# Sparse attention inside an eight-core layer: values as the stationary operand in two parts, exponentials as 256 moving columns, and other banks for scores and turns

## The chip, the cores and the metric

The kernel runs as one launch on the eight cores of one Trainium2 chip. Each core owns 128 of the 1024 query tokens and computes its part of every branch. The metric is the device time of the slowest core in microseconds (us), the median of several runs.

On each core TensorE (PE) multiplies, VectorE (DVE), ScalarE (ACT) and GpSimd (POOL) do everything else, and SyncE (SP) starts the DMAs. PE writes to eight banks of PSUM of 128 x 512 fp32 each. An fp32 number that must keep its precision is held as two fp32r tiles, a "high" (the rounded value) and a "low" (what is left), since PE takes fp32r operands in one pass; a plain fp32 matmul leaves two records in the trace. The stationary operand of a matmul is loaded first, and the moving one streams through it; its columns are the length of the matmul.

## The reference, cut to what matters

One layer: three token mixers on the same normalised input, merged by gates, then an MLP. The change touches the mixer `_nsa` alone. For each of 8 heads it has three branches: compressed keys, a sliding window and selected blocks. The last two are, per block of 128 queries:

```python
s = jnp.einsum('bqgrd,bqgld->bqgrl', qi, k_sel).astype(f32) * scale
s = s + bias_tab[_rel_bucket(dist), g_ix].transpose(0, 1, 2, 4, 3)
p = _masked_softmax(s, (dist >= 0)[:, :, :, None, :])
o_slc = jnp.einsum('bqgrl,bqgld->bqgrd', p.astype(v_sel.dtype), v_sel)
...
o = gi[..., 0:1] * o_cmp + gi[..., 1:2] * o_slc + gi[..., 2:3] * o_win
```

A head has 64 columns. The kernel masks unselected blocks by a large negative number, so a selected head is computed over all 1024 keys (8 tiles of 128), a window head over 640 (5 tiles).

## The kernel before

The stages of a core follow one another on PE: the products of keys, values and decays for all tokens, GLA and compression, `sparse_attention` (about 232 to 347 us), stick-breaking, then the merge and the MLP. A weight matrix comes in *slots* of 256 rows x 512 columns (0.5 MB): SP loads it, ACT or POOL writes the high part (L267, L265), DVE or POOL the low part (L279), and `product_unit` (L302) makes six matmuls of 128 x 512 with it. Those units are the filler between all other PE work; `FILL` says how many of them each step of `sparse_attention` gets.

`sparse_attention` has N = 17 units: the compressed branch of all heads (`cmp`), then four times two window heads and two selected heads. PE's step s computes the scores of unit s (L1565 to L1573, one or two *pieces* of up to 512 columns, each into one of two score banks), runs the product units of the step, turns the exponentials of unit s-1 (L1593, `turn`, up to four 128 x 128 transposes into one bank, in two halves), and multiplies unit s-2 with its values (L1608, `values`, fp32: the turned exponentials `pT` are stationary, 64 columns of `kv` move). The other engines go along in program order:

- DVE in step s: `front(s)` adds the bias table to each piece (L1764) and takes the maximum (L1768), `factor(s-1)` makes gate / sum (L1775, L1777), `add_output(s-2)` adds the head's output to `acc` (L1814). In step 1 `cmp_normal` stands ahead of `front` (L1781 to L1787), in step 2 `choose` behind it (which blocks each query selects).
- ACT: `taken` copies each turned half out of the bank (L1697), the exponential of unit s (L1725), the highs of the slots.
- SP and POOL see nothing of the steps; they work through the slots.

The order on each engine is written out by hand; semaphores tie the engines together. A step of PE reads:

```python
if 2 < s < N:
    scores(s)
for x_ in todo[:1] if s == N else todo:
    product_unit(pe, *x_, hH, hL)
...
if 1 <= s <= N:
    turn(turn_of[s - 1, 0])
if s >= 2:
    values(s - 2)
if 1 <= s <= N:
    turn(turn_of[s - 1, 1])
```

After the last step come the first scores of stick-breaking (`stick_scores`, L1843) and its sums (L1908), which wait for DVE's softplus (L2007 to L2019).

Of the kernel before, what the change touches and what calls it, by code (L numbers as in the profile page):

```python
# [13 lines left out]
P = 128  # L14
ALU = mybir.AluOpType
ACT = mybir.ActivationFunctionType
F32 = mybir.dt.float32
# [63 lines left out]
def build(nc, x, w, out):  # L81
    ctx = ExitStack()
    with ctx:
# [1365 lines left out]
        def sparse_attention(block, output_low, queries_low):  # L1449
            sB = [at(f"sB{i}", x, [P, S]) for i, x in enumerate((X + 53, X + 83))]  # L1450
            pT = [at(f"pT{i}", X + 57 + 4 * i, [P, 8, P]) for i in range(2)]
# [8 lines left out]
            SCORES, TURN, OUT = (4, 5), 6, 7  # L1460

            grev = at("grev", X + 87.1875, [P, 24])
            g_turned, g_ok = sem("d_g_turned"), sem("d_gates")
# [14 lines left out]
            for u, (kind, h) in enumerate(units):  # L1478
# [6 lines left out]
            last_turn = {u: turn_of[u, 1] for u in range(N)}  # L1485

            LAST_TABLE_USE = {h: units.index(("slc", h)) for h in range(NH)}

            ex_ok, qp_ok = sem("d_expand"), sem("d_q_and_pen")
            SECOND_HALF = units.index(("slc", NH // 2 - 1)) + 1  # L1490
            scores_full, added, max_ok, pre_exp, exp_out, cmp_p, pen_ok = (
                sem("d_" + n) for n in ("scores", "added", "rowmax", "cmp_biased", "exp", "cmp_p", "pen"))
            t_full, t_out, pv, o_out = (sem("d_" + n) for n in ("turned", "turn_out", "pv", "o_out"))
            o_turned = sem("d_o_turned")
# [3 lines left out]
            FILL = [4, 4, 3, 3] + [2] * (N - 2)  # L1498
# [14 lines left out]
            lows_here = {N: highs[N - 1], N + 1: highs[N] + highs[N + 1]}  # L1513
            by_vector = lows_here[N] + lows_here[N + 1]
# [28 lines left out]
            def _(pe):  # L1543
                pe.wait_ge(ex_in, 16)

                def scores(u):
                    kind, h = units[u]
                    for n in range(first_piece[u], first_piece[u + 1]):
                        _, a, m = pieces[n]
                        b = bank[SCORES[n % 2]]  # L1550
                        if n >= 2:
                            pe.wait_ge(added, n - 1)
# [23 lines left out]
                def turn(n):  # L1576
                    u, a, m = turns[n]
                    b = bank[TURN]
                    if n:
                        pe.wait_ge(t_out, n)  # L1580
                    else:
                        pe.wait_ge(g_ok, 1)
                    if u == "pen":
                        pe.wait_ge(pen_ok, 1)
                        last = pe.transpose(b[0:NSEL, 0:P], pen[:, :], const("ident"))
                    elif units[u][0] == "cmp":
                        pe.wait_ge(cmp_p, 1)
# [8 lines left out]
                def values(u):  # L1596
                    kind, h = units[u]
                    pe.wait_ge(t_out, last_turn[u] + 1)
                    if u:
                        pe.wait_ge(o_out, u)  # L1600
                    if kind == "cmp":
                        for h in range(NH):
                            last = pe.matmul(bank[OUT][:, h * ND:(h + 1) * ND], pT[u % 2][0:NCMP, h, :], vcn[:, :], start=True, stop=True)
                    else:
                        t0, n, c0 = (WT0, NWT, KV_VW) if kind == "win" else (0, NT, KV_VS)
                        dst = bank[OUT][:, (u % 8) * ND:(u % 8 + 1) * ND]
                        for i in range(n):
                            last = pe.matmul(dst, pT[u % 2][:, i, :], kv[:, t0 + i, c0:c0 + ND], start=(i == 0), stop=(i == n - 1))  # L1608
                    last.then_inc(pv, 1)

                for s in range(N + 2):
                    todo = steps[s]
                    if s == N + 1:
                        values(N - 1)
# [3 lines left out]
                        for u in range(2):  # L1618
                            stick_scores(pe, u, z_full)
                        for x_ in todo:  # L1620
                            product_unit(pe, *x_, hH, hL)
                        continue
                    if s == 0:
# [3 lines left out]
                        pe.matmul(bank[TURN][:, 0:24], const("flip"), gatef[:, :], start=True, stop=True).then_inc(g_turned, 1)  # L1627
# [3 lines left out]
                    if s == 1:  # L1631
                        scores(s)
                        for x_ in todo:
                            product_unit(pe, *x_, hH, hL)
# [4 lines left out]
                    if s == 3:  # L1639
# [3 lines left out]
                        for x_ in todo[2:]:  # L1643
                            product_unit(pe, *x_, hH, hL)
                        todo = []
# [767 lines left out]
```

## Time and profile before

| | us |
|---|---|
| median of 3 runs (lowest, highest) | 519.59 (517.17, 587.41) |
| the profiled execution's own time | 518.22 |
| its span (first to last instruction, slowest core) | 516.4 |
| spans of the eight cores | 512.4 to 516.4 |
| PE busy in the span | 505.2 |
| DVE, ACT, POOL busy | 353.8, 314.4, 92.9 |

The span is that of core 1, and all rows below are of that core. The time of an execution is the span and some 1.8 us around it. Busy times are shares of a span with stages of different limits; what a change in one stage is worth has to be read in that stage.

### The profile page before, as it was taken

To read this page: it belongs to the slowest core of one execution; us is meant where nothing else is said; L and a number is where in the kernel's file an instruction comes from. 1 tells how busy PE (TensorE), PEld (TensorE's weight loads), DVE (VectorE), ACT (ScalarE), POOL (GpSimd) and SP (SyncE) were. 2 spreads that over 40 slices of the span, in tenths; PEclk is the share of its full clock that TensorE was granted. 3 is DMA by queue.
4 is the path that set the end of the run, shared out by engine and by line. 5 is a ranking of instruction groups with operands and counts; after the bars stand their busy time and mean duration, and the time that the engine had idled before them with its cause. 6 is when DMAs were issued, how large, how long until landed. Compare 5 with 4: busy or idle time off the path is not lost.

```text
span 516.4 us, 6986 instructions; the slowest of 8 cores (512.4 to 516.4 us)
## 1 busy us (share of the span) xinstructions
PE 505.2 (98%) x2625; PEld 419.6 (81%) x2625; DVE 353.8 (69%) x460; ACT 314.4 (61%) x452; POOL 92.9 (18%) x50
## 2 busy tenths in 40 slices
PE   7999999979999999999999999999999999999997
PEld 4998876867888888778888888888987787888885
DVE  3876799667433703837554465669898889998993
ACT  3946896668310232441263448797998579988880
POOL 1000000000004536656533027900000000000000
PEclk9999999989999999999999999999999999999999
DMA  8970846886624121352061329979989999999951
GB/s 224 325 246 4 203 164 191 229 270 190 204 82 111 64 83 42 89 161 81 1 193 53 83 67 239 284 197 316 323 245 328 333 336 331 310 339 334 319 182 41
DMA packets 30461, 100.89 MB, mean 195 GB/s; under 512 B 5643, under 2 KB 5899, under 8 KB 30428
## 3 DMA queue, kind: packets, MB, share of 16 engines
q1 hardware_dynamic: 30428, 100.45, 62.8%
q8 instruction: 21, 0.34, 0.3%
q14 instruction: 12, 0.10, 0.1%
HBM read 98.79 MB, written 0.60 MB: 192 GB/s over the span
## 4 chain that ended last, share of the span: by engine, by line
PE 83%; ACT 6%; DVE 5%; DMA 4%; issue 2%; SPq 0%; ACTq 0%; DVEq 0%
PE bank L302 62%; PE bank L1608 4%; ACT wh L267 2%; PE bank L1593 2%; DMA xt<-xt 2%; DMA w<-nsa_wk 2%; PE bank L318 1%; PE bank L1202 1%; PE bank L1565 1%; DVE wl L279 1%; PE bank L1843 1%; PE bank L642 1%; PE bank L1569 1%; PE bank L644 1%; PE bank L1925 1%
## 5 line engine op out<-in xcount | busy, mean ns | idle before, releaser
L279 DVE TENSOR_TENSOR wl<-stage,wh 128x1024 fp32r<-128x1024 f32 (+1 forms) x129 | 151.9, 1215 | 31.2 <-ACT wh L267 30.7
L267 ACT CAST wh<-stage 128x1024 fp32r<-128x1024 f32 (+1 forms) x140 | 141.5, 1047 | 37.3 <-PE bank L302 37.2
L302 PE MATMUL bank<-wh,hH 128*128 128x512 f32 (+2 forms) x272 | 106.4, 391 | 2.4 <-DVE hL L942 1.4
L302 PE MATMUL bank<-wh,hL 128*128 128x512 f32 (+2 forms) x272 | 102.7, 378 | 0.0
L302 PE MATMUL bank<-wl,hH 128*128 128x512 f32 (+2 forms) x272 | 102.7, 378 | 0.0
L279 POOL TENSOR_TENSOR wl<-stage,wh 128x1024 fp32r<-128x1024 f32 x26 | 62.5, 2416 | 31.3 <-ACT wh L267 30.1
L265 POOL TENSOR_TENSOR wh<-stage,one 128x1024 fp32r<-128x1024 f32 x15 | 28.4, 1896 | 210.5 <-PE bank L302 210.5
L302 PEld LDWEIGHTS bank<-wh,hH 128*128 128x128 f32 x272 | 51.5, 189 | 15.1 <-DVE wl L279 2.7
L302 PEld LDWEIGHTS bank<-wl,hH 128*128 128x128 f32 x272 | 51.3, 189 | 9.0
L302 PEld LDWEIGHTS bank<-wh,hL 128*128 128x128 f32 x272 | 51.5, 189 | 7.6 <-issue 0.2
L302 PE MATMUL bank<-hH,wh 128*128 128x512 f32 x128 | 51.4, 402 | 0.4 <-DVE wl L279 0.4
L302 PE MATMUL bank<-hH,wl 128*128 128x512 f32 x128 | 50.0, 391 | 0.0
L302 PE MATMUL bank<-hL,wh 128*128 128x512 f32 x128 | 49.9, 390 | 0.0
L1697 ACT COPY pT<-bank 128x512 f32<-128x512 f32 (+2 forms) x34 | 17.3, 509 | 47.9 <-PE bank L1593 40.2
L302 PEld LDWEIGHTS bank<-hH,wh 128*128 128x128 f32 x128 | 24.0, 188 | 5.9 <-DVE wl L279 0.9
L302 PEld LDWEIGHTS bank<-hH,wl 128*128 128x128 f32 x128 | 24.0, 188 | 5.2
L302 PEld LDWEIGHTS bank<-hL,wh 128*128 128x128 f32 x128 | 24.1, 188 | 4.5
L1764 DVE TENSOR_TENSOR sB<-bank,table 128x512 f32<-128x512 f32 (+1 forms) x32 | 17.4, 584 | 12.9 <-PE bank L1569 6.4
L302 PE MATMUL bank<-wh,h2H 128*128 128x512 f32 x64 | 26.0, 406 | 0.1
L302 PE MATMUL bank<-wl,h2H 128*128 128x512 f32 x64 | 25.1, 391 | 0.0
L302 PE MATMUL bank<-wh,uH 128*128 128x512 f32 x64 | 25.0, 391 | 0.0
L1608 PE MATMUL bank<-kv,pT 128*128 128x64 f32 x208 | 25.0, 271 | 0.0
(326 smaller groups left out, 857.0 us busy)
## 6 DMA issues: line engine op xcount, KB each, us to landing
stage<-w_up SPq DMA_DIRECT2D x32, 512.0 KB, 17.3
stage<-w_down SPq DMA_DIRECT2D x32, 512.0 KB, 18.7
stage<-w_mg SPq DMA_DIRECT2D x24, 512.0 KB, 6.4
stage<-w_gv SPq DMA_DIRECT2D x8, 512.0 KB, 11.4
stage<-w_gk SPq DMA_DIRECT2D x8, 512.0 KB, 5.3
stage<-w_sk SPq DMA_DIRECT2D x8, 512.0 KB, 3.5
stage<-w_sv SPq DMA_DIRECT2D x8, 512.0 KB, 3.3
table<-bias_rev SPq DMA_DIRECT2D x8, 512.0 KB, 5.2
```

Source lines behind the costliest of these rows:

```text
L265: ins = eng.tensor_tensor(dst, src, with_dim(with_dim(one[:, 0], 1, 2), 2, n), ALU.mult)
L267: ins = eng.copy(dst, src)
L279: eng.tensor_tensor(WL[x_.part][:, :, 0:n], staged(x_), WH[x_.part][:, :, 0:n].bitcast(F32), ALU.subtract).then_inc(w_low[x_.part], 1)
L302: last = pe.matmul(dst, lhs, rhs, start=(j == 0 and n == 0), stop=(j == g.nslots - 1 and n == 5))
L318: last = pe.matmul(bank[b][:, :], x32[:, 2 * j + kk, :], staged(x_)[:, kk, :], start=(j == 0 and kk == 0), stop=(j == g.nslots - 1 and kk ...
L642: pe.matmul(bank[7][:, cols], blkS[i][:, 4 * c + m, :], w1H[n % 2][:, m, :], start=(c == 0 and m == 0), stop=(c == CHUNKS - 1 and m == 3))
L644: last = pe.matmul(bank[7][0:64, cols], blkS[i][:, 4 * c + m, 0:64], w1L[n % 2][:, m, :], start=False, stop=(c == CHUNKS - 1 and m == 3), ...
L1202: last = pe.matmul(bank[7][:, hs], ktok[t % 2][:, hs], gv[:, t, hs], start=False, stop=True, skip_group_check=True)
L1593: last = pe.transpose(b[:, i * P:(i + 1) * P], sB[u % 2][:, (a + i) * P:(a + i + 1) * P], const("ident"))
L1608: last = pe.matmul(dst, pT[u % 2][:, i, :], kv[:, t0 + i, c0:c0 + ND], start=(i == 0), stop=(i == n - 1))
L1697: act.copy(pT[u % 2][0:k, a:a + m, :], b[0:k, 0:m * P].rearrange("p (j c) -> p j c", j=m)).then_inc(t_out, 1)
L1764: dve.tensor_tensor(sB[u % 2][:, a * P:(a + m) * P], bank[SCORES[n % 2]][:, 0:m * P], table[h % 2][:, (t0 + a) * P:(t0 + a + m) * P], ALU. ...
```

## The change

**Values.** Behind the projections, ACT and DVE split the window's and the selected branch's values into high and low, side by side in `kvR` (128 columns per key tile). ACT copies the turned exponentials as fp32r highs, DVE subtracts (`turn_low`) to get their lows, so that `pT` holds 256 columns per key tile. One matmul per key tile now has `kvR` as stationary and the 256 columns as moving operand. The sum, [128, 256], holds the output transposed in four quadrants. DVE adds the two column halves (`sum_output`, a reduction over strided columns of PSUM into `oT`), PE brings it back (`back`, an fp32 matmul of `oT` with two stacked identities of 64, which adds the row halves), and `add_output` reads that. `values` runs in two halves, each behind its own half of the turn.

**Banks.** There are two turn banks instead of one, and one score bank instead of two: the second piece of a unit waits until DVE has added the first, and is placed behind a product unit (in step 1 behind two).

**Smaller edits.** FILL begins 4, 4, 2, 5 instead of 4, 4, 3, 3; the lows of two slots move from DVE's step N to POOL; `factor` multiplies by a `tensor_scalar` (new L1817) instead of a `tensor_tensor`; ACT's first high of a step goes ahead of the second `taken`; in the last step the product units stand ahead of the values, and the last `back` between the first two `stick_scores`.

```diff
-            SCORES, TURN, OUT = (4, 5), 6, 7
+            SCORES, TURN, OUT = 4, (6, 5), 7
...
-            FILL = [4, 4, 3, 3] + [2] * (N - 2)
+            FILL = [4, 4, 2, 5] + [2] * (N - 2)
...
-            lows_here = {N: highs[N - 1], N + 1: highs[N] + highs[N + 1]}
-            by_vector = lows_here[N] + lows_here[N + 1]
+            by_vector = highs[N] + highs[N + 1]
+            lows_here = {N + 1: by_vector}
...
-                        if n >= 2:
-                            pe.wait_ge(added, n - 1)
+                        if n:
+                            pe.wait_ge(added, n)
...
-                            last = pe.matmul(dst, pT[u % 2][:, i, :], kv[:, t0 + i, c0:c0 + ND], start=(i == 0), stop=(i == n - 1))
+                    pe.wait_ge(t_low, lows_until[turn_of[u, n]] + 1)
+                    if n == 0:
                         pe.wait_ge(o_out, u)
...
+                    for i in range(m):
+                        last = pe.matmul(bank[OUT][:, 0:2 * P], kvR[:, t0 + a + i, c0:c0 + 2 * ND],
+                                         pT[n][:, i, :, :].rearrange("p e c -> p (e c)"), start=(a + i == 0), stop=(a + i == nk - 1))
...
+                def back(u):
+                    pe.wait_ge(o_sum, u)
+                    pe.matmul(bank[OUT][:, 2 * P + (u % 4) * ND:2 * P + (u % 4 + 1) * ND], oT[:, :], two_idents[:, :],
+                              start=True, stop=True).then_inc(o_back, 1)
...
                     if 2 < s < N:
                         scores(s)
-                    for x_ in todo[:1] if s == N else todo:
+                    if 2 < s < N:
+                        values(s - 2, 0)
+                    for x_ in todo[:1]:
                         product_unit(pe, *x_, hH, hL)
...
-                    if 1 <= s <= N:
-                        turn(turn_of[s - 1, 0])
-                    if s >= 2:
-                        values(s - 2)
...
+                    if 1 < s < N:
+                        scores(s, 1)
+                    turn(turn_of[s - 1, 0])
+                    values(s - 2, 1)
+                    for x_ in todo[1:2] if s == N else todo[1:]:
+                        product_unit(pe, *x_, hH, hL)
+                    turn(turn_of[s - 1, 1])
+                    if s > 2:
+                        back(s - 2)
...
-                    link(dve.tensor_tensor(share[:, n:n + 1], rowsum[:, n:n + 1], grev[:, g:g + 1], ALU.mult))
+                    link(dve.tensor_scalar(share[:, n:n + 1], rowsum[:, n:n + 1], grev[:, g:g + 1], None, ALU.mult))
...
+                def sum_output(u):
+                    dve.wait_ge(pv, 2 * u + 1)
+                    if u > 1:
+                        dve.wait_ge(o_back, u - 1)
+                    dve.tensor_reduce(oT[:, :], bank[OUT][:, 0:2 * P].rearrange("p (e c) -> p c e", e=2), AX.X, ALU.add).then_inc(o_sum, 1)
...
                     if 2 <= s <= N:
                         factor(s - 1)
-                    if s >= 2:
+                    if s > 2:
+                        sum_output(s - 2)
+                        if s <= N:
+                            turn_low(s - 1, 0)
+                    if s > 2:
                         add_output(s - 2)
+                    if 2 <= s <= N:
+                        turn_low(s - 1, 1)
```

How this moves instructions is seen at three places. The first is PE in step 1, from the last filler of step 0 to the turn of the compressed branch (`kwH`, `kwL`: window keys; `qS`: queries; `wh`, `wl`, `hH`, `hL`: highs and lows of a slot and of the input; `sB`: exponentials). Before:

```order
L302 MATMUL bank<-wl_71,hH 128x512
L1565 MATMUL bank<-kwH,qS 128x512
L1571 MATMUL bank<-kwL,qS 128x512
L1573 MATMUL bank<-windowb,identb 128x512
L1565 MATMUL bank<-kwH,qS 128x128
L1571 MATMUL bank<-kwL,qS 128x128
L302 MATMUL bank<-wh_72,hH 128x512
...
L1589 MATMUL bank<-cst,sB_2404 63x128 x4
```

And now:

```order
L302 MATMUL bank<-wl_71,hH 128x512
L1572 MATMUL bank<-kwH,qS 128x512
L1578 MATMUL bank<-kwL,qS 128x512
L1580 MATMUL bank<-windowb,identb 128x512
L302 MATMUL bank<-wh_72,hH 128x512
...
L1572 MATMUL bank<-kwH,qS 128x128
L1578 MATMUL bank<-kwL,qS 128x128
...
L1598 MATMUL bank<-cst,sB_2404 63x128 x4
```

The second piece (128 columns) has moved behind 12 of the 24 filler matmuls of the step.

The second place is PE in step 7, in which a selected head's scores come first (`ksH`, `ksL`: selected keys; `qP`: queries with the penalty of unselected blocks). Before:

```order
L1565 MATMUL bank<-ksH,qS 128x512
L1569 MATMUL bank<-ksL,qP 128x512
...
L302 MATMUL bank<-wh_68,hH 128x512
...
L1593 MATMUL bank<-cst,sB_2404 128x128 x4
L1608 MATMUL bank<-kv,pT_2407 128x64 x5
L1593 MATMUL bank<-cst,sB_2404 128x128
```

And now:

```order
L1572 MATMUL bank<-ksH,qS 128x512
L1576 MATMUL bank<-ksL,qP 128x512
L1619 MATMUL bank<-pT_2406,kvR 128x256 x4
...
L1572 MATMUL bank<-ksH,qS 128x512
L1576 MATMUL bank<-ksL,qP 128x512
L1602 MATMUL bank<-cst,sB_2404 128x128 x4
L1619 MATMUL bank<-pT_2407,kvR 128x256
...
L1602 MATMUL bank<-cst,sB_2404 128x128
L1625 MATMUL bank<-two_idents,oT 128x64
```

The four values of the first half stand behind the first piece, one product unit behind them (left out), then the second piece, the first turn, the last value, the other product unit (left out), the second turn, and `back`, which was not there.

The third place is DVE in the same step. Before:

```order
L1764 TENSOR_TENSOR sB_2405<-bank,table_128 128x512 x2
L1768 TENSOR_REDUCE small_2416<-sB_2405 128x1
L1775 RECIPROCAL small_2417<-small_2417 128x1
L1777 TENSOR_TENSOR small_2418<-small_2417,grev 128x1
L1814 SCALAR_TENSOR_TENSOR acc<-bank,small_2418,acc 128x64
```

And now:

```order
L1804 TENSOR_TENSOR sB_2405<-bank,table_128 128x512 x2
L1808 TENSOR_REDUCE small_2420<-sB_2405 128x1
L1815 RECIPROCAL small_2421<-small_2421 128x1
L1817 TENSOR_SCALAR small_2422<-small_2421,grev 128x1
L1860 TENSOR_REDUCE oT<-bank 128x128
L1848 TENSOR_TENSOR pT_2406<-bank,pT_2406 128x4x128
L1871 SCALAR_TENSOR_TENSOR acc<-bank,small_2422,acc 128x64
L1848 TENSOR_TENSOR pT_2407<-bank,pT_2407 128x128
```

The sum of unit 5 (L1860), for which `back` waits, stands behind both adds, the maximum and the factor of the step; one low stands between it and `add_output`.

## Rows read from the trace of the kernel before

**Rows 1.** The page, busy time by engine (share, instructions).

```profile
PE 505.2 (98%) x2625; PEld 419.6 (81%) x2625; DVE 353.8 (69%) x460; ACT 314.4 (61%) x452; POOL 92.9 (18%) x50
```

**Rows 2.** What PE waited for: total us, times, longest.

```profile
PE bank L642 <- DVE w1L L1065: 3.1, 1, 3.1
...
PE bank L1593 <- ACT pT L1697: 0.2, 1, 0.2
```

**Rows 3.** The chain that ended last: start, us, what.

```profile
105.00 1.24 DVE w1L L1065
...
286.54 1.06 PE bank L1608 x10
...
292.15 1.73 PE bank L1608 x16
293.88 0.44 PE bank L1593 x4
...
438.16 10.91 PE bank L302 x48
```

**Rows 4.** PE's timeline, first and behind the last of 16 fp32r 128x256 matmuls.

```profile
137.46 0.28 PE L642 MATMUL bank<-w1H,blkS 128*128 128x256 f32 x1
...
139.32 0.40 PE L302 MATMUL bank<-hH,wh 128*128 128x512 f32 x1
```

**Rows 5.** PE's timeline in step 1 and in step 8.

```profile
237.32 0.39 PE L1565 MATMUL bank<-kwH,qS 128*128 128x512 f32 x1
...
282.69 0.40 PE L1565 MATMUL bank<-ksH,qS 128*128 128x512 f32 x1
...
283.17 0.40 PE L302 MATMUL bank<-wh,hH 128*128 128x512 f32 x1
```

**Rows 6.** DVE's timeline, steps 1, 2 and 8; in brackets the idle time before.

```profile
240.10 1.08 DVE L1785 TENSOR_REDUCE impp<-sB 128x63 f32<-128x504 f32 x1
...
242.80 0.87 DVE L1764 TENSOR_TENSOR sB<-bank,table 128x512 f32<-128x512 f32 x2
...
250.29 0.42 DVE L1801 TENSOR_REDUCE pen<-gt 128x16 f32<-128x256 f32 x1
...
282.99 1.29 DVE L1764 TENSOR_TENSOR sB<-bank,table 128x512 f32<-128x512 f32 x2 [0.35 <-PE bank L1569]
284.32 1.22 DVE L1768 TENSOR_REDUCE small<-sB 128x1 f32<-128x1024 f32 x1
285.45 0.15 DVE L1775 RECIPROCAL small<-small 128x1 f32<-128x1 f32 x1
...
287.70 0.28 DVE L1814 SCALAR_TENSOR_TENSOR acc<-bank,small,acc 128x64 f32<-128x64 f32 x1 [1.90 <-PE bank L1608]
```

**Rows 7.** A low made from PSUM in the MLP, by line: ns min/median/max.

```profile
L2304 DVE TENSOR_TENSOR uL<-bank,uH x8: 682/687/693, 436.2 to 504.3; 128x512 fp32r<-128x512 f32 x8
```

**Rows 8.** The handover to stick-breaking: DVE's timeline, then PE's.

```profile
342.71 4.62 DVE L279 TENSOR_TENSOR wl<-stage,wh 128x1024 fp32r<-128x1024 f32 x4
...
349.15 0.69 DVE L2019 TENSOR_TENSOR sspL<-ssp,sspH 128x512 fp32r<-128x512 f32 x1
...
342.31 2.00 PE L1843 MATMUL bank<-sqT,sk 128*128 128x128 f32 x16
...
352.12 0.39 PE L1908 MATMUL bank<-sspH,striR 128*128 128x512 f32 x1
```

**Rows 9.** The old factor by line: ns min/median/max.

```profile
L1777 DVE TENSOR_TENSOR small<-small,grev x16: 159/159/2070, 251.2 to 335.4; 128x1 f32<-128x1 f32 x16
```

**Rows 10.** Timeline of POOL and DVE at 208 us.

```profile
208.40 1.90 POOL L265 TENSOR_TENSOR wh<-stage,one 128x1024 fp32r<-128x1024 f32 x1 [2.54 <-PE bank L302]
...
208.56 1.76 DVE L451 TENSOR_SCALAR stat<-stat 128x4 f32<-128x4 f32 x1
```

**Rows 11.** PE's timeline behind its longest wait.

```profile
106.28 0.45 PE L642 MATMUL bank<-w1H,blkS 128*128 128x256 f32 x1 [3.06 <-DVE w1L L1065]
```

**Rows 12.** Stretch behind that wait: us, PE, PEld, DVE, ACT, POOL busy, PEclk, DMA.

```profile
106.00:110.00 4.00, 3.72 (x13) 3.32 (x14) 3.93 (x7) 4.00 (x6) 0.00 (x0) 0.57 0.69 231
```

More of the change, by code:

```diff
@@ L1485, in sparse_attention @@
             last_turn = {u: turn_of[u, 1] for u in range(N)}
+            split_turns = [n for n, (u, _, _) in enumerate(turns) if u != "pen" and units[u][0] != "cmp"]
+            lows_until = [sum(m < n for m in split_turns) for n in range(len(turns) + 1)]
             LAST_TABLE_USE = {h: units.index(("slc", h)) for h in range(NH)}
-            ex_ok, qp_ok = sem("d_expand"), sem("d_q_and_pen")
+            expand_gates_values, qp_ok = sem("d_expand_gates_values"), sem("d_q_and_pen")
             SECOND_HALF = units.index(("slc", NH // 2 - 1)) + 1
-            scores_full, added, max_ok, pre_exp, exp_out, cmp_p, pen_ok = (
-                sem("d_" + n) for n in ("scores", "added", "rowmax", "cmp_biased", "exp", "cmp_p", "pen"))
+            scores_full, added, max_ok, exp_out, cmp_p_and_pen = (
+                sem("d_" + n) for n in ("scores", "added", "rowmax", "exp", "cmp_p_and_pen"))
             t_full, t_out, pv, o_out = (sem("d_" + n) for n in ("turned", "turn_out", "pv", "o_out"))
+            t_low, o_sum, o_back = (sem("d_" + n) for n in ("turn_low", "o_sum", "o_back"))
             o_turned = sem("d_o_turned")
@@ L1613, in _ @@
                     if s == N + 1:
-                        values(N - 1)
+                        for x_ in todo:
+                            product_unit(pe, *x_, hH, hL)
+                        values(N - 1, 0)
+                        values(N - 1, 1)
                         for i in range(4):
@@ L1617, in _ @@
                         pe.wait_ge(q_ok, 1)
[L1618 to L1621, printed above, removed]
+                        stick_scores(pe, 0, z_full)
+                        back(N - 1)
+                        stick_scores(pe, 1, z_full)
                         continue
@@ L1626, in _ @@
                         scores(s)
-                        pe.matmul(bank[TURN][:, 0:24], const("flip"), gatef[:, :], start=True, stop=True).then_inc(g_turned, 1)
+                        pe.matmul(bank[TURN[0]][:, 0:24], const("flip"), gatef[:, :], start=True, stop=True).then_inc(g_turned, 1)
                         for x_ in todo[1:]:
@@ L1689, in taken @@
                     act.wait_ge(t_full, n + 1)
-                    b = bank[TURN]
+                    b = bank[TURN[n % 2]]
                     if u == "pen":
@@ L1726, in _ @@
                                            accum_out=rowsum[:, s % 4:s % 4 + 1]).then_inc(exp_out, 1)
+                    for s_ in highs[s][:1]:
+                        high(act, s_)
                     if 1 <= s <= N:
@@ L1731, in _ @@
                         high_halves(1)
+                    if s == 0:
+                        value_high(KV_KW, KV_VW, WT0)
+                        value_high(KV_KS, KV_VS, 0)
                     for g, i in ends[s]:
                         product_out(g, i)
-                    for s_ in highs[s]:
+                    for s_ in highs[s][1:]:
                         high(act, s_)
@@ L1822, in _ @@
                         front(s)
+                    if s == 0:
+                        link(dve.tensor_tensor(two_idents[:, :], const("ident")[:, 0:ND], const("ident")[:, ND:2 * ND], ALU.add))
+                    if s == 1:
+                        value_low(1, KV_KW, KV_VW, WT0)
                     if s == 2:
+                        turn_low(1, 0)
+                        add_output(0)
                         choose()
```

127 lines of the change are left out of this document (76 added, 51 removed).

## Prediction

> **What bounds the kernel now.** I read the page's busy times first: PE is busy 505.2 of 516.4 us [rows 1]. Then the list of what PE waited for: its longest wait is 3.1 us, at 106 us, and the list ends with the one wait of the sparse stage, 0.2 us [rows 2]. So from 110 us to the end PE has no gap to close: it is bound by its own work, and the product units stand in every step as cover for the other engines. An edit in the sparse stage is then worth two things: the PE work that it takes away or adds, one to one, and the waits of PE that it makes. The second are read from PE's and DVE's timelines, since the change puts a DVE operation between two PE operations of the same step (`sum_output`, then `back`).
>
> I count against the profiled execution, 518.22 us (span 516.4 and 1.8 around it). The median of the three runs, 519.59, lies 1.4 above it.
>
> **PE's work.** Removed: the values of eight window heads, 1.06 us each (10 records, five tiles), and of eight selected ones, 1.73 each (16 records) [rows 3], 8 x 2.79 = 22.3 us. Added: as many tiles, 104, each one fp32r matmul with 256 moving columns. Sixteen of that shape run from 137.46 to 139.32, 0.1165 us each [rows 4], so 12.1 us. Added too: 16 `back`, an fp32 matmul of 128x64, two records at 1.06/10, 0.21 us, so 3.4 us. Net **-6.8 us**. The weight loads are no extra term in these pitches, as each row is from a run of matmuls with its own loads.
>
> **Step 1: the one score bank.** The second piece of unit 1 may start only when DVE has added the first. DVE has `cmp_normal` ahead of that add: the first add starts at 242.80 [rows 6] and, 0.69 us long by a like operation [rows 7], releases PE at about 243.5. PE is there early: first piece at 237.32 [rows 5], 0.70 long by its three matmuls, two units at 1.364 (48 matmuls in 10.91 us [rows 3], six to a unit), so 240.75. PE waits **+2.75 us**, with the turns and all later work behind it. Nothing covers it: the other two units of the step stand behind the waiting piece. `cmp_normal` waits for nothing on PE, so it doesn't move.
>
> **The later steps: `back` behind DVE's front.** `back(s-2)` ends PE's step s and waits for `sum_output(s-2)`, which on DVE stands behind both adds, the maximum and the factor of the step. With a selected head in front (steps 3, 4, 7, 8, 11, 12, 15, 16), from the end of the second piece on PE: to the start of DVE's add 0.30 (a piece ends at 282.69 [rows 5], the add starts at 282.99 [rows 6]); add to maximum 0.72 (0.69 [rows 7] and a gap of 0.03); maximum to factor 1.13 (284.32 to 285.45 [rows 6]); reciprocal, factor and two gaps 0.39 (0.15 [rows 6], 0.16 [rows 9]); the sum itself, s; DVE to PE 0.05 (105.00 + 1.24 [rows 3] to 106.28 [rows 11]). That is 2.59 + s. PE has in the meantime: four transposes 0.44 [rows 3], a value matmul 0.12, a unit 1.36, then one transpose 0.11 or four 0.44: 2.04 in the first selected step of a pair (3, 7, 11, 15), 2.37 in the second. So PE waits 0.55 + s and 0.22 + s.
>
> The sum's price is not in the trace. It makes 128 numbers of 256 that lie 128 apart in PSUM. The nearest rows: 256 elements in line took 0.42, and 504 in strides 1.08 [rows 6]; with the 0.15 that a short operation costs, the latter is 1.84 ns an element, 0.62 for 256. I take 0.62, as the reduction is strided, and keep 0.42 as the lower end. [...] A wait of 1.17 and of 0.84, four times each, makes **+8.0 us** (6.4 with s = 0.42). The window steps have no such wait: their add is of 128 columns and their maximum of 640, while PE has four value matmuls in place of one, 2.4 to 2.7 us against about 1.75 + s.
>
> **The step behind.** The first half of the values waits for `add_output` of the unit before. On DVE a `turn_low` (0.69 [rows 7]) stands between the sum and `add_output` (0.28 [rows 6]), so with gaps it ends 1.06 behind the sum; PE has `back` and the next first piece in that time, 0.26 + 0.47 (282.69 to 283.17 [rows 5]) or, where a window follows, 0.26 + 0.70. Waits: 0.33 four times and 0.10 three times (step 17 has a unit there), **+1.6 us** (1.2 to 1.8). These two waits would be gone if `back` stood a unit later; as it stands, two filler units a step don't cover both.
>
> **Small terms.** In two steps (9, 13) ACT's high goes ahead of the second `taken`, by which `turn_low`, the next add and the second piece come later: 0.3 each, **+0.6** (0 to 1.2). DVE's added work is 32 lows at up to 0.69 and 15 sums, and DVE is idle for 1.9 us in a step like 8 [rows 6], so none of it is a term by itself. The two lows that move to POOL, the value highs on ACT in step 0 and the penalty (`choose`, one unit further on) are costed at nothing: PE's fillers of the steps hide them; without that cover the penalty would cost up to 1.
>
> **Handover.** In step 18 the values now come behind the units, and `add_output(16)` behind `back`. Before, DVE starts its four lows at 342.71 and ends the softplus at 349.84, 7.13 us [rows 8], and PE needs it at 352.12, 9.81 after the end of the values at 342.31. Of those 9.81, two units (2.73) now lie ahead; with the last `back` and its wait (0.3) PE has 7.35. DVE starts the lows 1.76 after the values (0.30, the sum 0.62, `back` 0.26, then 0.30 and 0.28), and is done at 8.9. **+1.5 us** (0 to 2).
>
> Sum: -6.8 + 2.75 + 8.0 + 1.6 + 0.6 + 1.5 = +7.65, so 518.2 + 7.65 = **526 us**, against the median 519.59 some 1.2% slower. The bounds of its terms: 6.4, 1.2, 0, 0 give 521.8; 8.0, 1.8, 1.2, 2 and 1 for the penalty give 528.2. I keep 522 to 529 as its own range.
>
> **Rivals.**
> (a) *DVE stays under PE's cover.* If DVE's chain were 1.2 us shorter than I count, or as much more PE work lay under it, `back` and the values would not wait and the handover would shrink: 518.2 - 6.8 + 2.75 + 0.6 = 514.8 us. For it: a sum as cheap as the 0.28 of `add_output` gives 0.34 of the 1.2, and DVE has idle time in every step before. Against it: that idle time lies behind the factor, which is where the sum begins, and 2.59 is from rows, with 2.04 on the other side.
> (b) *Slower: the factor stays shut out by POOL.* The old factor, one number per partition, has a median of 0.16 us but up to 2.07 [rows 9]; and a small `tensor_scalar` that began just behind a POOL operation ended with it, 1.76 us [rows 10]. If the new factor is held in the same way, the hold is now on the path to `back`: some five late steps with POOL at work, 0.9 to 1.9 each, on top of waits that are there, +5: 531 us. It decides wherever a POOL operation runs at the factor of a selected step, and exceeds 0.3. Against it: the held `tensor_scalar` has four numbers a partition. [...]
> (c) *The clock falls in step 1.* Behind the 3.06 us idle at 106.28 [rows 11] the granted clock was 0.57 over 106 to 110 [rows 12], partly at its level of 1.2 GHz, a loss of 4 x 0.43 = 1.7 us. The wait of 2.75 is nearly as long: 527.7 us.
>
> **How the numbers follow.** The forecast has 0.62, (a) 0.15, (b) 0.12, (c) 0.08, the rest 0.03. The predicted time is 526. A change of 2% (509.2 and 530.0) is about what a measurement of this kernel can tell from no change. Slower than that: most of (b), and what unknown waits add to the forecast and (c), 0.15; faster 0.02; within 0.83. The range is 514.5 to 531: the upper end takes in (b), the lower (a), whose mechanism turns the sign.
>
> **What would show it.** In the profile of the changed kernel: values of 0.47 or so for four matmuls in place of 1.06 and 1.73; in the list of what PE waited for a wait of about 2.7 for L1804 at 241 us, eight waits of some 1 us at L1625 for L1860, seven of 0.1 to 0.3 at L1619 for L1871, one of 1.5 at the stick-breaking sums for the softplus; L1860 at 0.6 us; L1817 without long ones. I would be wrong if `back` finds its sum ready (L1860 much under 0.4, or DVE's front faster than its rows), if PE's 256-column matmuls don't keep their pitch with a new stationary tile each, or if SP's loads, which are gated by used slots, came later by more than the shift of the units.

## The result and the profile after

The changed kernel takes 527.72 us (median of 5 runs, 526.54 to 564.53) against 519.59. The ratio is 1.0165, 95% interval 1.0119 to 1.021; it leaves out executions in which cores of one die had a lower clock than the others, as those of 544.60 and 564.53 us. The kernel has become slower by 1.2 to 2.1%. Its profiled execution took 527.53 us, with a span of 525.7 on core 7 and 521.0 to 525.7 over the cores; all rows below are of core 7 unless another is named.

The page's first part answers to [rows 1]: PE has 72 records fewer (104 for the values in place of 208, and 32 for `back`), and still counts as busy 1.7 us longer. Busy time takes in the modelled end of the matmul ahead of each wait, and matmuls at a lower clock, so it doesn't show what PE's work came to.

```profile
PE 506.9 (96%) x2553; PEld 414.0 (79%) x2553; DVE 370.2 (70%) x509; ACT 316.7 (60%) x454; POOL 98.0 (19%) x52
```

What PE waited for (total us, times, longest), to be set beside [rows 2], where the sparse stage had 0.2 us:

```profile
PE bank L1625 <- DVE oT L1860: 5.0, 8, 0.8
...
PE bank L1572 <- DVE sB L1804: 2.8, 2, 2.6
PE bank L1979 <- DVE sspL L2090: 1.9, 2, 1.3
```

Eight waits at `back` (L1625) for the sum, one long one at the second piece of step 1 (L1572), two at the sums of stick-breaking (L1979): the places that were forecast, but for the second of these two. The list takes the modelled end of the matmul ahead, so it understates a wait behind short matmuls; sizes are better read from the spacing of records. PE's timeline, in step 1, step 3 and the start of step 4, step 6, step 7, then at the second sums of stick-breaking (the columns are those of [rows 5]):

```profile
236.23 0.39 PE L1572 MATMUL bank<-kwH,qS 128*128 128x512 f32 x1
...
239.45 0.39 PE L302 MATMUL bank<-wl,hH 128*128 128x512 f32 x1
242.39 0.48 PE L1572 MATMUL bank<-kwH,qS 128*128 128x128 f32 x1 [2.55 <-DVE sB L1804]
...
260.31 0.63 PE L1619 MATMUL bank<-pT,kvR 128*128 128x256 f32 x4
260.78 0.40 PE L302 MATMUL bank<-wh,hH 128*128 128x512 f32 x1
...
262.40 0.40 PE L1576 MATMUL bank<-ksL,qP 80*128 80x512 f32 x1
262.63 0.60 PE L1602 MATMUL bank<-cst,sB 128*128 128x128 f32 x4
262.99 0.36 PE L1619 MATMUL bank<-pT,kvR 128*128 128x256 f32 x1
263.19 0.40 PE L302 MATMUL bank<-wh,hH 128*128 128x512 f32 x1
...
264.58 0.27 PE L1602 MATMUL bank<-cst,sB 128*128 128x128 f32 x1
265.61 0.43 PE L1625 MATMUL bank<-two_idents,oT 128*128 128x64 f32 x2 [0.76 <-DVE oT L1860]
265.85 0.48 PE L1572 MATMUL bank<-ksH,qS 128*128 128x512 f32 x1
266.17 0.39 PE L1576 MATMUL bank<-ksL,qP 80*128 80x512 f32 x1
266.51 0.71 PE L1619 MATMUL bank<-pT,kvR 128*128 128x256 f32 x4
267.06 0.40 PE L302 MATMUL bank<-wh,hH 128*128 128x512 f32 x1
...
283.09 0.33 PE L1625 MATMUL bank<-two_idents,oT 128*128 128x64 f32 x2
283.23 0.48 PE L1572 MATMUL bank<-ksH,qS 128*128 128x512 f32 x1
...
288.22 0.28 PE L1602 MATMUL bank<-cst,sB 128*128 128x128 f32 x1
289.27 0.43 PE L1625 MATMUL bank<-two_idents,oT 128*128 128x64 f32 x2 [0.77 <-DVE oT L1860]
...
364.99 0.39 PE L1989 MATMUL bank<-sspL,sstrictR 128*128 128x512 f32 x1
365.89 0.50 PE L1979 MATMUL bank<-sspH,striR 128*128 128x512 f32 x1 [0.52 <-DVE sspL L2090]
```

DVE's timeline of step 3 shows what `back` at 265.61 waits for: maximum, reciprocal, factor, and only then the sum.

```profile
262.83 0.69 DVE L1804 TENSOR_TENSOR sB<-bank,table 128x512 f32<-128x512 f32 x1 [1.53 <-PE bank L1576]
263.56 1.22 DVE L1808 TENSOR_REDUCE small<-sB 128x1 f32<-128x1024 f32 x1
264.69 0.15 DVE L1815 RECIPROCAL small<-small 128x1 f32<-128x1 f32 x1
264.88 0.21 DVE L1817 TENSOR_SCALAR small<-small,grev 128x1 f32<-128x1 f32 x1
265.13 0.42 DVE L1860 TENSOR_REDUCE oT<-bank 128x128 f32<-128x256 f32 x1
265.47 0.68 DVE L1848 TENSOR_TENSOR pT<-bank,pT 128x512 fp32r<-128x512 f32 x1
266.08 0.28 DVE L1871 SCALAR_TENSOR_TENSOR acc<-bank,small,acc 128x64 f32<-128x64 f32 x1
```

By line (ns min/median/max), the two DVE operations whose price was open:

```profile
L1860 DVE TENSOR_REDUCE oT<-bank x16: 424/425/426, 265.1 to 352.1; 128x128 f32<-128x256 f32 x16
```

```profile
L1817 DVE TENSOR_SCALAR small<-small,grev x16: 212/214/216, 258.0 to 347.0; 128x1 f32<-128x1 f32 x16
```

Last, the granted clock (PEclk, third from the right) behind the wait of step 1, on core 7 and on core 1:

```profile
242.00:250.00 8.00, 7.61 (x26) 5.99 (x27) 1.85 (x4) 0.98 (x2) 1.55 (x1) 0.58 0.21 66
```

```profile
242.00:250.00 8.00, 7.12 (x41) 5.82 (x41) 3.74 (x8) 2.15 (x5) 3.67 (x2) 1.00 0.22 68
```

PE had been idle for 2.6 us on both. Core 7, with a granted clock of 0.58, then ran mostly at the 1.2 GHz level; core 1, with 1.00, stayed at 2.4.

**The stretch.** From the first scores of step 1 to the first sums of stick-breaking, PE does the same product units in both kernels (258 matmuls on L302), so this length is a yardstick free of everything ahead and behind. Before, it is 114.8 us on every core (237.32 to 352.12 on core 1 [rows 5, 8]). After, it is 121.4 on cores 1 and 4, about 123 on cores 0, 2, 3, 5 and 6, and 124.4 on core 7. The differences lie wholly between step 1 and step 3 (20.7, 22.2 to 22.3, 23.6 us). One loss lies behind the stretch: from its end on, every core needed 164.2 to 164.4 us before and 165.1 to 165.6 after. On core 7 that is the wait at the second sums (365.89 in the lines above), 0.9 us with the matmul behind it, and the kernel before had none there.

### The profile page after: what moved, and what is told of

The parts are those of the page before. It is cut to its first block, busy times and chain, and to the rows that moved or that the text cites. A ratio compares the mean times of both kernels' runs of the same rounds, so it can differ in the third digit from the quotient of the medians.

```text
span 525.7 us, 6915 instructions; the slowest of 8 cores (521.0 to 525.7 us)
## 1 busy us (share of the span) xinstructions
PE 506.9 (96%) x2553; PEld 414.0 (79%) x2553; DVE 370.2 (70%) x509; ACT 316.7 (60%) x454; POOL 98.0 (19%) x52
## 4 chain that ended last, share of the span: by engine, by line
PE 76%; DVE 12%; ACT 6%; DMA 3%; issue 3%; SPq 0%; ACTq 0%; DVEq 0%
PE bank L302 57%; PE bank L1619 2%; DVE wl L279 2%; ACT wh L267 2%; DVE small L1808 2%; DMA w<-nsa_wk 2%; DMA xt<-xt 1%; PE bank L1572 1%; DVE sB L1804 1%; PE bank L318 1%; PE bank L1202 1%; PE bank L1602 1%; PE bank L1625 1%; PE bank L642 1%; PE bank L1576 1%
## 5 line engine op out<-in xcount | busy, mean ns | idle before, releaser
L279 DVE TENSOR_TENSOR wl<-stage,wh 128x1024 fp32r<-128x1024 f32 (+1 forms) x127 | 149.6, 1216 | 30.6 <-ACT wh L267 30.0
L302 PE MATMUL bank<-wh,hH 128*128 128x512 f32 (+2 forms) x272 | 107.2, 394 | 0.8 <-DVE hL L949 0.5
L302 PE MATMUL bank<-wh,hL 128*128 128x512 f32 (+2 forms) x272 | 103.7, 381 | 0.0
L302 PE MATMUL bank<-wl,hH 128*128 128x512 f32 (+2 forms) x272 | 103.6, 381 | 0.0
L279 POOL TENSOR_TENSOR wl<-stage,wh 128x1024 fp32r<-128x1024 f32 x28 | 67.3, 2412 | 35.7 <-ACT wh L267 34.5
L302 PEld LDWEIGHTS bank<-wh,hH 128*128 128x128 f32 x272 | 52.1, 191 | 13.0 <-DVE wl L279 2.2
L302 PEld LDWEIGHTS bank<-wl,hH 128*128 128x128 f32 x272 | 51.8, 190 | 9.2
L302 PEld LDWEIGHTS bank<-wh,hL 128*128 128x128 f32 x272 | 52.0, 191 | 6.8 <-issue 0.2
L302 PE MATMUL bank<-hH,wh 128*128 128x512 f32 x128 | 51.5, 402 | 0.4 <-DVE wl L279 0.4
L302 PE MATMUL bank<-hH,wl 128*128 128x512 f32 x128 | 50.0, 391 | 0.0
L302 PE MATMUL bank<-hL,wh 128*128 128x512 f32 x128 | 50.0, 390 | 0.0
L1804 DVE TENSOR_TENSOR sB<-bank,table 128x512 f32<-128x512 f32 (+1 forms) x32 | 18.8, 588 | 27.2 <-PE bank L1576 14.4
L1729 ACT CAST pT<-bank 128x512 fp32r<-128x512 f32 (+1 forms) x32 | 16.1, 503 | 36.3 <-PE bank L1602 36.3
L302 PEld LDWEIGHTS bank<-hH,wh 128*128 128x128 f32 x128 | 24.0, 188 | 6.0 <-DVE wl L279 0.9
L302 PEld LDWEIGHTS bank<-hH,wl 128*128 128x128 f32 x128 | 24.0, 188 | 5.2
L302 PEld LDWEIGHTS bank<-hL,wh 128*128 128x128 f32 x128 | 24.1, 188 | 4.5
L302 PE MATMUL bank<-wh,h2H 128*128 128x512 f32 x64 | 25.9, 405 | 0.1
L302 PE MATMUL bank<-wh,uH 128*128 128x512 f32 x64 | 25.0, 391 | 0.0
L302 PE MATMUL bank<-wl,h2H 128*128 128x512 f32 x64 | 25.0, 391 | 0.0
L302 PE MATMUL bank<-wh,h2L 128*128 128x512 f32 x64 | 24.9, 390 | 0.0
```

The source lines that it names most:

```text
L279: eng.tensor_tensor(WL[x_.part][:, :, 0:n], staged(x_), WH[x_.part][:, :, 0:n].bitcast(F32), ALU.subtract).then_inc(w_low[x_.part], 1)
L302: last = pe.matmul(dst, lhs, rhs, start=(j == 0 and n == 0), stop=(j == g.nslots - 1 and n == 5))
L1729: act.copy(pT[half][:, 0:m, 0, :], src).then_inc(t_out, 1)
L1804: dve.tensor_tensor(sB[u % 2][:, a * P:(a + m) * P], bank[SCORES][:, 0:m * P], table[h % 2][:, (t0 + a) * P:(t0 + a + m) * P], ALU.add).th ...
```

## The experiments

They ran on two chips, on which cores 0 to 3 show a clock of 0.8 to 0.9 from 430 to 500 us in the MLP (profiles of late_piece, changed_again, sum_first, both_mended and both_mended_again); for the kernel before the same cores have 0.93 to 0.98 as the mean of whole executions. Totals are therefore set only against the runs of before in the same group, and the mechanism is read from the stretch, where its lower end is that of cores with a clock of 1.00 unless said otherwise. Medians in us; a ratio without an interval is that of the medians.

| run | median (lowest to highest) | before in its group | ratio | stretch |
|---|---|---|---|---|
| late_piece | 532.32 (531.62 to 534.72) | 529.00 | 1.006 | 118.9, all cores |
| back_later | 531.11 (530.19 to 532.03) | 529.00 | 1.004 | 117.3 to 120.3 |
| old_factor | 541.27 (540.70 to 542.29) | 529.00 | 1.023 | 126.9 to 128.5 |
| both | 527.59 (526.21 to 532.13) | 529.00 | 0.997 | 113.6, all cores |
| changed_again | 536.04 (534.86 to 538.43) | 529.21 | 1.013 | 121.3 to 124.3 |
| sum_first | 542.87 (541.93 to 570.42) | 529.21 | 1.027 (1.019 to 1.035) | 127.7 to 130.8 |
| old_banks | 544.51 (543.57 to 546.71) | 529.21 | 1.029 | 129.7 to 132.8 |
| both_mended | 525.35 (524.49 to 527.23) | 529.21 | 0.993 | 111.1, all cores |
| sum_then_low | 545.28 (543.33 to 557.86) | 536.59 | 1.016 | 123.2 to 124.9 |
| values_behind_unit | 542.34 (541.54 to 552.06) | 536.59 | 1.011 | 120.3 to 122.7 |
| both_mended_again | 532.32 (530.99 to 534.72) | 536.59 | 0.992 | 111.1, all cores |

**changed_again** gives the yardstick on the chip of most other runs.

> The changed kernel as it is, for a comparison on the same chip as the others of this group. From the first scores of step 1 to the first sums of stick-breaking (the stretch, below) it took 121.5 us on cores without a fall of the clock and 123 to 124.4 on the others, against 114.8 before; the whole 1.0165 of before. Both theories expect this again, 1.012 to 1.021.

It repeated: 121.3 on four cores, 122.9 on three and 124.3 on one, and other cores than before were the long ones.

**late_piece** takes away the wait of step 1 alone:

```diff
-                        for x_ in todo[:2]:
-                            product_unit(pe, *x_, hH, hL)
-                        scores(s, 1)
-                        for x_ in todo[2:]:
+                        for x_ in todo:
                             product_unit(pe, *x_, hH, hL)
+                        scores(s, 1)
                         turn(turn_of[0, 0])
```

> The changed kernel with one move: in step 1 the second score piece stands behind all four product units instead of two. Theory A (PE waits there for DVE's first add, 2.6 us, and the idle time costs some cores the clock for another 1.5 to 2.9 us, the slowest ones among them): PE reaches the piece 6.1 us after the first one, when the add has ended; the wait at L1804 falls from 2.6 to under 0.3, no core shows a granted clock under 1 behind it, and the time falls from 527.7 to about 523 (522 to 524.5). Rival: the chain cmp_normal, adds, maximum and exponential of unit 1 is what step 2 waits for anyway; then the wait turns up again at the turns of step 2 and the time stays at 526 to 528.

The long wait is gone; of the list of PE's waits on core 0 one row is left for that line (its DVE lines lie two higher):

```profile
PE bank L1572 <- DVE sB L1802: 0.2, 1, 0.2
```

All eight cores need 18.1 to 18.2 us from step 1 to step 3, and the clock of core 7 in the window above is 1.00. The wait cost 2.6, and the fall of the clock another 0, 1.6 or 2.9, core by core. Against before the total fell from 1.013 in changed_again to 1.006, some 3.5 us. Theory A holds; the rival falls.

**back_later** moves `back` and `add_output` a step on and joins the halves of the values (PE's step, the DVE part is named in the expectation):

```diff
-                    if 2 < s < N:
-                        values(s - 2, 0)
                     for x_ in todo[:1]:
                         product_unit(pe, *x_, hH, hL)
-                    if s == N:
-                        values(s - 2, 0)
+                    if s > 3:
+                        back(s - 3)
...
                     turn(turn_of[s - 1, 0])
+                    if s > 2:
+                        values(s - 2, 0)
                     values(s - 2, 1)
...
                     turn(turn_of[s - 1, 1])
-                    if s > 2:
-                        back(s - 2)
```

> The changed kernel with back moved one step on: back(s-3) stands behind the first product unit of step s, both halves of the values behind the first turn, and add_output(s-3) on DVE between the two adds of the step. Theory A (back waits because sum_output stands behind DVE's front of the same step): the eight waits at back, 6.4 us by the spacing of PE's records, and the short ones ahead of the values, about 1, are gone; step 1 is as it was; 527.7 becomes about 520.5 (519 to 522). Rival: the chain through turn, ACT's copy, the low and the values is as tight as back was; the waits move to the values or to the second score piece, and the time stays above 524.5.

Half right. No wait at `back` is left, but the stretch fell by 4.1 us, not 7. PE's timeline (core 1) shows where the rest went:

```profile
292.37 0.33 PE L1572 MATMUL bank<-kwH,qS 128*128 128x128 f32 x1 [0.96 <-DVE sB L1803]
...
315.14 0.33 PE L1572 MATMUL bank<-kwH,qS 128*128 128x128 f32 x1 [0.96 <-DVE sB L1803]
...
332.08 0.50 PE L1572 MATMUL bank<-ksH,qS 128*128 128x512 f32 x1 [0.32 <-DVE sB L1803]
339.01 1.17 PE L1619 MATMUL bank<-pT,kvR 128*128 128x256 f32 x8 [1.32 <-DVE acc L1872]
```

**both** joins the two and sets one of the four lows of the last step ahead of the last sum.

> The first two moves together, and one of DVE's four lows of the last step ahead of the last sum. Theory A (the change saves PE work, and three waits on DVE eat it): 527.7 less 2.6 for step 1, 1.5 to 2.9 for the clock, 7 for back and the values, 1.2 for the softplus: about 515 (513.5 to 517), under the kernel before. Rival (values of 256 columns save too little, or ACT and DVE have become the bound of a step): 519 or more.

The stretch is 113.6: under the 114.8 of before, but the gain is 1 us and not 4, for the same four waits stand in it. **both_mended** takes them away by two moves:

```diff
-                    for s_ in highs[s][:1]:
-                        high(act, s_)
                     if 1 <= s <= N:
                         taken(turn_of[s - 1, 1])
...
+                    if s == N:
+                        add_output(s - 3)
                     if 2 <= s <= N:
                         factor(s - 1)
```

> The kernel of both moves (second piece of step 1 behind four units, back one step on, one low ahead of the last sum), whose stretch was 113.6 us, with two more moves: ACT's highs of a step again behind the second copy, and in step 17 DVE's add_output ahead of the factor. Theory A: the two waits of 0.95 at the second piece in steps 9 and 13 come from ACT's high, the one of 1.32 at the values of step 17 from DVE's factor that waits for the exponential; all three go: 110.4 (109.8 to 111.2), 4 us under the kernel before, ratio 0.985 to 0.995. Rival: the copies weren't what came late, or the highs now come late for the units of the steps that follow: above 112.5.

The stretch is 111.1, 3.7 us under that of before, and from its start through stick-breaking PE's longest waits are now those of this list (core 4):

```profile
PE bank L1982 <- DVE sspL L2093: 0.9, 2, 0.7
...
PE bank L302 <- POOL wl L279: 0.8, 1, 0.8
```

So ACT's high ahead of the second copy did cost 0.96 in steps 9 and 13 once nothing else was later. The rival's late highs show at most as the 0.8: a low of POOL, which waits for ACT's high, comes late in step 13. Of the 0.9, 0.2 ends the stretch; the 0.7 is the wait at the second sums, behind the stretch, so about 1 us of the 3.7 is given back there. **both_mended_again** repeats it.

> The kernel both_mended as it was, in five rounds for an interval. Its stretch, 3.7 us under that of the kernel before, and no more idle time of PE over 1 us in it: ratio to before 0.993 (0.988 to 0.997). If the gain of the stretch were given back later (loads, ACT), 0.998 to 1.004.

The ratio of the medians was 0.993 in one group and 0.992 in the other; in the second, the slowest of its runs, 534.72, lies under the fastest of before, 535.78. These totals hold the low clock of cores 0 to 3 in either kernel; that less time is needed in the sparse stage itself rests on the stretch, 111.0 to 111.2 on all 16 cores of the two runs' profiles against 114.8.

**old_factor** undoes the `tensor_scalar`.

```diff
-link(dve.tensor_scalar(share[:, n:n + 1], rowsum[:, n:n + 1], grev[:, g:g + 1], None, ALU.mult))
+link(dve.tensor_tensor(share[:, n:n + 1], rowsum[:, n:n + 1], grev[:, g:g + 1], ALU.mult))
```

> The changed kernel with the factor as a tensor_tensor of two SBUF inputs again, as it was before the change. Theory A (beside a POOL operation this form is held until that operation ends, and the factor now stands ahead of the sum that back waits for): some of the 16 factors take 0.9 to 2 us instead of 0.21, those in steps with a selected head lengthen the wait at back one to one: 3 to 5 us in all, 531 to 533. Rival: POOL's operations don't fall on these factors any more, or the holds lie in window steps, which have cover: 527 to 528.5.

The factor by line (core 0) and, on DVE's timeline of core 1, one of its holds with the sum behind it:

```profile
L1817 DVE TENSOR_TENSOR small<-small,grev x16: 159/160/2002, 257.8 to 352.2; 128x1 f32<-128x1 f32 x16
```

```profile
329.67 2.01 DVE L1817 TENSOR_TENSOR small<-small,grev 128x1 f32<-128x1 f32 x1
331.71 0.42 DVE L1860 TENSOR_REDUCE oT<-bank 128x128 f32<-128x256 f32 x1
```

The hold ends with an operation of POOL (L279, 329.28 to 331.66). On every core five of the 16 factors took 0.6 to 2.0 us. The stretch from step 3 on grew by 5.5 us on six cores, a little over theory A's 3 to 5, and by 3.9 on two. Without this edit the change would have come out slower by 2.3%.

**sum_first** and **sum_then_low** ask whether DVE's order alone is at fault. In the first, the sum stands between adds and maximum and `add_output` ahead of the factor:

```diff
+                    if u > 2:
+                        sum_output(u - 2)
                     dve.wait_ge(added, first_piece[u + 1])
...
+                    if 2 < s < N:
+                        add_output(s - 2)
                     if 2 <= s <= N:
                         factor(s - 1)
```

> The changed kernel with DVE's order alone changed: sum_output stands between the adds and the maximum, add_output ahead of the factor; PE's order stays. Theory A (back waits because the sum stands behind the maximum and the factor, 1.13 + 0.39 us): back is reached by PE 2.0 us behind the second piece and the sum ends 1.5 behind it, so the eight waits (6.4 us by PE's spacing) go, some 0.2 to 0.5 us before the values are left; the stretch falls from 121.5 to about 115.5 on cores without a fall of the clock. Rival: the maximum and the exponential, now 0.4 later, are as late; the waits move to the turns or to the second piece and the stretch stays above 119.

Theory A fell here. The waits at `back` went, and 14 longer ones came at the values (core 0):

```profile
PE bank L1619 <- DVE pT L1850: 10.9, 14, 0.9
```

`add_output` waits for `back`, which ends PE's step, and the low behind it is what PE's next step begins with. In the second run the low stays ahead:

> The changed kernel with sum_output on DVE between the adds and the maximum and nothing else moved (the low stays ahead of add_output, which in the run sum_first stood behind it). Theory B, formed after that run (as long as PE ends a step with back and begins the next with values, the low and add_output of one step must both end within back and one score piece; DVE's order only chooses which of them is late): no wait at back, but the values wait for add_output, which ends 3.9 us behind the second piece while PE is there after 2.7 to 3.6: 1.1 four times, 0.6 three times, 0.2 and 0.7 in window steps, 7 to 10 us in place of the 7 removed; the stretch 120 to 125 (121.3 for the changed kernel). Theory A alone (only the place of the sum matters): 115 to 117.

```profile
PE bank L1619 <- DVE acc L1873: 5.3, 10, 0.8
PE bank L1572 <- DVE sB L1804: 4.0, 4, 2.6
```

Ten waits for `add_output` in place of eight for the sum, 123.2 as theory B has it. Neither of the two orders on DVE mended this; `back` a step on in PE's order did.

**old_banks** sets two score banks and one turn bank back (SCORES (4, 5), one turn bank 6, the waits to match).

> The changed kernel with two score banks and one turn bank, as before the change; order of all engines as changed. Theory A (the wait of step 1 is the price of the single score bank, but the second turn bank is what keeps the second turn from waiting for the low of the first, which stands behind the sum on DVE): step 1 loses its 2.6 us and no core loses its clock there, but in each later step the second turn waits for the sum and 0.68 more: 5 to 9 us more in all; the stretch 123 to 129. Rival (the single score bank costs more than the second turn bank gives): the stretch comes out under 121.

Step 1 to step 3 fell to 18.3 us on all cores, and the stretch rose to 129.7 at least. Here the clock was at 0.95 to 0.98 from 255 to 355 us on every core, so 1.6 to 5 us of it are the clock's, by an estimate from that share of 100 us; what is left, about 128, is as foreseen. One of the 14 waits on PE's timeline (core 1), at the second turn. The trace names no releaser for it; DVE's low of the first turn, for which the edit makes the second turn wait, ended at 267.94:

```profile
268.05 0.63 PE L1602 MATMUL bank<-cst,sB 128*128 128x128 f32 x4 [1.53 <-issue]
```

With lows made by DVE, the second turn bank is worth far more (100.7 us from step 3 on against 111.4, 1.6 of it the clock's) than the second score bank (2.6 and what the clock adds).

**values_behind_unit** is a test of a small term: both_mended with the values behind the second unit.

> The kernel both_mended (stretch 111.1) with both halves of the values behind the second product unit of the step instead of behind the turn. The values take 0.1165 us a tile and some 0.09 once a group; theory C: the 0.09 is what the transposes ahead leave unhidden of the first weight load, and behind the long matmuls of a unit it is gone: 15 groups, -1.3 us, stretch 109.8 (109.3 to 110.3). Rival: the 0.09 belongs to every change of shape, or the later values make the sum late: 111 or more.

The sum, now behind later values, came late for everything after it, and the stretch grew by 9.2 us: the rival's second half. At first sight theory C's term is gone: five values take 0.68 us behind the turn in both_mended (262.24 to 262.92, core 4), and 0.60 behind the unit here (core 5). First both_mended:

```profile
261.88 0.60 PE L1602 MATMUL bank<-cst,sB 128*128 128x128 f32 x4
262.24 0.84 PE L1619 MATMUL bank<-pT,kvR 128*128 128x256 f32 x5
262.92 0.40 PE L302 MATMUL bank<-wh,hH 128*128 128x512 f32 x1
```

Then this run:

```profile
263.19 0.60 PE L1602 MATMUL bank<-cst,sB 128*128 128x128 f32 x4
263.55 0.47 PE L302 MATMUL bank<-wh,hH 128*128 128x512 f32 x1
263.86 0.39 PE L302 MATMUL bank<-wh,hL 128*128 128x512 f32 x1
...
265.01 0.76 PE L1619 MATMUL bank<-pT,kvR 128*128 128x256 f32 x5
265.61 0.60 PE L1602 MATMUL bank<-cst,sB 128*128 128x128 f32 x4
```

But in both runs the four transposes take 0.36 from start to start, not 0.44 [rows 3], and what follows them takes 0.08 more: in both_mended the first value, here the first matmul of the unit, 0.31 in place of 0.23. The 0.08 moved with the place behind the turn; it is a shift between two records and no work of the values. Counted as in the next section, PE's work in the stretch is 108.0 us in both_mended and 108.1 here. Theory C falls.

## Why the prediction came out where it did

The time came out 1.7 us above the forecast. The mechanism was right: PE's work fell as forecast, and the losses stand at step 1, at `back` behind a selected head's front and at the handover. That the time came so near is partly luck: the forecast's terms were 1.1 us too high for the stretch, and two losses that it left out, the fall of the clock and a second wait at the handover, made up for that.

To part PE's work from its waits, each time between the starts of two PE operations in the stretch is set against the shortest one between the same operations, with the same one ahead, in any of these runs; what exceeds that by more than 0.04 us is called a wait. On core 1, at a clock of 1.00 with either kernel, the stretch of 114.8 us holds 0.4 of waits before, and that of 121.4 holds 13.9 after.

- **PE's work**: -6.8 forecast; 114.4 less 107.5, -6.9 found. A tile of the values costs its 0.12 behind a turn: from 262.63 to 263.19 stand four transposes and one value, 0.56 = 0.44 + 0.12. Four tiles take 0.47 behind scores with no wait (260.31 to 260.78) and 0.55 behind a wait (266.51 to 267.06).
- **Step 1**: 2.75 forecast; 239.45 to 242.39 less 0.23 for the matmul is 2.7, with 0.1 more at the matmul behind it 2.8. late_piece takes 2.6 of it back.
- **`back`**: 8.0 forecast, 7.2 found. The wait is 289.27 - 288.22 - 0.11 = 0.94 in a first selected step and 0.6 to 0.8 in a second, 6.3 in all; and `back` itself takes 0.24 behind a wait (265.61 to 265.85) in place of 0.14 (283.09 to 283.23), 0.8 in all. The front is as computed. The mis-sized term is the sum, 0.62 taken, 0.42 found: the lower end, worth 1.6. The 0.1 that the first matmul behind a wait costs was left out, and gave half of that back. The Trainium skill ("SBUF — State Buffer", section "Door 1: The DMA port swizzle") states of matmuls that access to PSUM that isn't contiguous slows them down significantly. DVE's reduction shows no such price here: L1860 reads two columns 128 apart in 0.425 us, the time of the reduction of 256 elements in line in SBUF [rows 6].
- **The step behind**: 1.6 forecast, 1.3 found, and in part at other places. The values wait for `add_output` in all seven later steps that begin with a selected head's scores (4, 7, 8, 11, 12, 15, 16): 266.17 + 0.235 to 266.51 is 0.11, and the first value behind it takes 0.08 more. Forecast were 0.33 in four of them and 0.10 in the window steps 5, 9 and 13, where none is over 0.06; those of 7, 11 and 15 were missed. sum_then_low shows that this place is no slack.
- **Small terms**: 0.6 forecast, 0.7 found in steps 9 and 13. back_later shows 0.96 in each: part of that delay had been hidden by the waits at `back`.
- **Handover**: 1.5 forecast and 1.5 found at the first sums. But the softplus is late for the second sums too, 0.9 more, behind the stretch: the term was computed for one wait and has two.

The found terms of the stretch, -6.9 + 2.8 + 7.2 + 1.3 + 0.7 + 1.5, make 6.6 (0.3 of smaller waits and the 0.4 of before nearly cancel), and the stretch without a fall of the clock is 6.6 longer.

Of the rivals, (a) fell with the eight waits. (b) fell: L1817 was never held. Its 16 records take 212 to 216 ns, and six of them begin and end inside an operation of POOL. The Trainium skill ("VectorE: DVE Perf Modes", section "Mode 2×_2P — use both read ports for one tensor") states that the mode with both read ports splits the outermost dimension that is not one, and wants it even, or odd and equal in source and destination; a single number has no such dimension, and the 16 records agree. The mechanism of (b) is real, as old_factor shows for the form with two SBUF inputs. (c) I had set up wrongly, as something that happens in place of the forecast. It happens beside it: on six of eight cores, 1.5 us on five and 2.9 on the slowest, which sets the time. 518.2 + 6.6 + 2.9 + 0.9 = 528.6; core 7 began step 1 at 236.23 and core 1 before at 237.32, 1.1 earlier, which leaves the profiled 527.5. That (c) names nearly this time is chance. What decides which cores fall behind the same wait stays open.

## What to carry to other kernels

When an engine is full, price a change by its own work and then by the round trips that it adds: here PE gained 6.9 us and lost some 12 at three places that wait for DVE (2.8 in step 1, 7.2 at `back`, 2.4 at the handover). Most of it was lost since `back` asked for a result that stood last in DVE's order of the same step. Such a wait goes away when the consumer moves a step on in the order of the full engine; changing only the producer's order moved it, in both orders tried. When a group of short matmuls seems dearer in one place than in another, add up the records on both sides first: a price can stand in the neighbour's record. And a wait of PE as long as that of step 1 should be booked with a fall of the clock that can follow it on some cores, the slowest among them: 0, 1.5 or 2.9 us here.

## What was not expected of the hardware

A DVE reduction over PSUM columns 128 apart took 0.425 us for 256 elements, no more than one in line. An idle time of PE of 2.6 us was followed by a loss of 0, 1.6 or 2.9 us to the clock, on other cores in another execution, and in the six runs without that idle time in step 1 all 48 cores kept theirs there (18.1 to 18.3 us from step 1 to step 3). The record of the last of four short transposes was 0.08 us short, and what followed it, whether a value or a product matmul, took 0.08 longer. The first matmul behind a wait of PE took about 0.1 longer than without one.
